# A two-layer encoder with routed experts: expert weights in loads of 1 MB instead of 2 MB, each with its own semaphore and release

### What is the reference?

```python
def hier_moe(h, w_rg, b_rg, w_re, b_re, w_gate, w_up, w_down):
    # 4 groups of 8 experts; the best group, and in it the best 2 experts, for every token
    ...
    y = jnp.zeros_like(t)
    for g in range(N_GROUPS):
        a = jnp.einsum('td,edf->tef', t, w_gate[g])     # d = 1024, f = 256
        u = jnp.einsum('td,edf->tef', t, w_up[g])
        hid = jax.nn.silu(a) * u * comb[:, g, :, None]
        y = y + jnp.einsum('tef,efd->td', hid, w_down[g])
    return y.reshape(B, S, D)
```

### What does the change do?

Each unit is stored and loaded as two halves of 1 MB (128 partitions x 8 KB). Each half has its own landing semaphore for each buffer, and its own count in `freed`. In the gate and up matmuls TensorE waits for a half at each of the eight k steps and gives it back after it. For the down units it waits for both halves, and gives both back at once, where it gave the unit back before.

```diff
--- before.py
+++ after.py
@@ -63,7 +63,7 @@
 NUNIT = 6 * NIT
 BUF = [n % NBUF for n in range(NUNIT)]
 ORDER = (0, 2, 1, 3)
-FREED = NUNIT
+FREED = 2 * NUNIT
 
 
 def held_by(n):
@@ -170,7 +170,7 @@
         for v, w in ((0, g), (1, u)):
             out[:, :, 0:4].reshape(L, NIT, 4, P, 2, 4, 2, F)[:, :, :, :, :, n, v] = w[:, :, e].transpose(0, 1, 2, 4, 3, 5)
         out[:, :, 4:6].reshape(L, NIT, 2, P, 4, 2, 512)[:, :, :, :, n] = d[:, :, e].transpose(0, 1, 4, 3, 2, 5)
-    return out.reshape(L * NIT, 6, P, UNIT)
+    return np.ascontiguousarray(out.reshape(L * NIT, 6, P, 2, UNIT // 2).swapaxes(2, 3))
 
 
 def encoder_kernel(nc, const, x_in, w_in, w_up, w_out, w_units, final_norm, out):
@@ -319,7 +319,7 @@
         "gu_ps", "silu", "hid", "hidT_ps", "hidTa_sb", "hidTb_sb",
         "y_ps", "y_act", "y_dve", "x_act", "x_dve", "out_ready", "out_landed")}
     landed_in = [nc.alloc_semaphore(f"landed_in{n}") for n in range(len(IN_PARTS))]
-    landed = [nc.alloc_semaphore(f"landed_unit{b}") for b in range(NBUF)]
+    landed = [[nc.alloc_semaphore(f"landed_unit{b}_{h}") for h in range(2)] for b in range(NBUF)]
 
 
     x_d = x_in.rearrange("b (t p) d -> p (b t) d", p=P)
@@ -470,27 +470,29 @@
             for tt in range(TT):
                 sp.dma_start(x[:, tt, :], x_d[:, tt, :]).then_inc(s["x_landed"], 16)
 
-            def unit_load(l, n):
-
-                sp.dma_start(ring[:, BUF[n] * UNIT:(BUF[n] + 1) * UNIT], w_units[l * NIT + n // 6, n % 6]).then_inc(landed[BUF[n]], 16)
+            def unit_load(l, n, h):
+
+                at = BUF[n] * UNIT + h * (UNIT // 2)
+                sp.dma_start(ring[:, at:at + UNIT // 2], w_units[l * NIT + n // 6, n % 6, h]).then_inc(landed[BUF[n]][h], 16)
 
             def pass_loads(l, before, first):
 
                 for n in range(NUNIT):
                     held = held_by(n)
-                    if held is None and first:
-                        sp.wait_ge(s["freed_attn"], 4 * l + (1, 1, 1, 1, 1, 2, 3, 3, 4, 3)[BUF[n]])
-                    else:
-                        sp.wait_ge(s["freed"], FREED * before + (last_unit(BUF[n]) + 1 if held is None else FREED + held + 1))
-                        past(sp)
-                    unit_load(l, n)
+                    for h in range(2):
+                        if held is None and first:
+                            sp.wait_ge(s["freed_attn"], 4 * l + (1, 1, 1, 1, 1, 2, 3, 3, 4, 3)[BUF[n]])
+                        else:
+                            sp.wait_ge(s["freed"], FREED * before + (2 * last_unit(BUF[n]) if held is None else FREED + 2 * held) + h + 1)
+                            past(sp)
+                        unit_load(l, n, h)
 
             for l in range(L):
                 before = sp.snap(passes)
 
                 def unit_empty(b):
 
-                    sp.wait_ge(s["freed"], FREED * before + last_unit(b) + 1)
+                    sp.wait_ge(s["freed"], FREED * before + 2 * last_unit(b) + 2)
                     past(sp)
 
                 for n, (k0, k1) in enumerate(IN_PARTS):
@@ -769,16 +771,15 @@
                 with pe.Fori(0, npass):
                     done = pe.snap(passes)
 
-                    def unit_in(n):
-
-                        pe.wait_ge(landed[BUF[n]], unit_landed(n, done))
+                    def unit_in(n, h):
+
+                        pe.wait_ge(landed[BUF[n]][h], unit_landed(n, done))
 
                     def gate_up(i):
 
                         for k in range(KD):
                             n = 6 * i + k // 2
-                            if k % 2 == 0:
-                                unit_in(n)
+                            unit_in(n, k % 2)
                             for j in range(4):
                                 r0, w = (64 * (j % 2), 64) if wide(l, i) else (32 * ORDER[j], 32)
                                 mm = pe.matmul(ps[r0:r0 + w, gu_bank(l, i, j // 2), :].rearrange("p (w f) -> p w f", w=2),
@@ -786,7 +787,7 @@
                                                start=(k == 0), stop=(k == KD - 1))
                                 if wide(l, i) and k == KD - 1 and j == 1:
                                     mm.then_inc(s["gu_ps"], 1)
-                            if k in (1, 3, 5):
+                            if k < KD - 1:
                                 mm.then_inc(s["freed"], 1)
                         mm.then_inc(s["gu_ps"], 1 if wide(l, i) else 2)
 
@@ -800,7 +801,7 @@
                                                start=(which == 0 and c == 0), stop=(c == 1 and which == int(wide(l, i))),
                                                skip_group_check=True)
                                 if i < NIT - 1 and half == 1 and which == c == j == 0:
-                                    mm.then_inc(s["freed"], 1)
+                                    mm.then_inc(s["freed"], 2)
                         if which == int(wide(l, i)):
                             mm.then_inc(s["y_ps"], 1)
 
@@ -837,7 +838,8 @@
 
                         pe.wait_ge(s["gath_sb"], 2 * q + 4)
                         for half in range(2):
-                            unit_in(6 * i + 4 + half)
+                            unit_in(6 * i + 4 + half, 0)
+                            unit_in(6 * i + 4 + half, 1)
                             for which in range(2 if wide(l, i) else 1):
                                 if half == 0:
                                     pe.wait_ge(s["hidTb_sb" if which else "hidTa_sb"], u + 1)
```

### Where does the old version spend its time?

One profiled execution on the slowest core, in us unless ns is written; L12 is line 12 of the kernel. 1 busy time (PEld: TensorE's weight loads), 2 busy tenths in 40 slices (PEclk: granted clock), 3 DMA queues, 4 the chain that ended last, 5 costly groups with the idle time before them and its releaser, 6 DMA issues.

```text
span 769.3 us, 9455 instructions
## 1 busy us (share of the span) xinstructions
PE 672.7 (87%) x3622; PEld 361.8 (47%) x3622; DVE 209.5 (27%) x687; ACT 130.9 (17%) x375; POOL 39.2 (5%) x83
## 2 busy tenths in 40 slices
PE   6999699998999867767799997989799999999874
PEld 4564566455544322323255655654554543444321
DVE  2040776234211110100121338652520211111103
ACT  1021465001100000000102225630010100001001
POOL 2040000000000000000021300000000000000001
PEclk9999999797999999899999999989799999999998
DMA  9920940247999999999993039011889999999992
GB/s 372 431 91 1 376 171 1 109 162 322 430 428 426 427 429 426 428 426 427 424 429 155 1 125 420 3 52 58 368 323 428 427 428 426 427 428 428 426 428 109
DMA packets 18047, 234.57 MB, mean 305 GB/s; under 512 B 2000, under 2 KB 2128, under 8 KB 2768
## 3 DMA queue, kind: packets, MB, share of 16 engines
q1 hardware_dynamic: 17856, 233.87, 72.3%
q10 hardware_dynamic: 144, 0.07, 0.0%
HBM read 232.89 MB, written 1.05 MB: 304 GB/s over the span
## 4 chain that ended last, share of the span: by engine, by line
PE 65%; DMA 21%; DVE 8%; ACT 2%; issue 2%; DVEq 1%; POOLq 1%; SPq 0%; ACTq 0%
DMA ring<-expert_units_dram 21%; PE banks L579 15%; PE banks L784 12%; PE banks L657 8%; PE banks L798 7%; PE banks L546 6%; PE banks L811 6%; PE banks L682 3%; PE banks L609 2%; PE banks L616 1%; PE banks L713 1%; PE banks L536 1%; PE banks L720 1%; ACT ring L926 1%; PE banks L566 1%
## 5 line engine op out<-in xcount | busy, mean ns | idle before, releaser
L784 PE MATMUL banks<-ring,shared 128*32 128x512 f32 (+1 forms) x1024 | 143.5, 624 | 24.8 <-DMA ring<-expert_units_dram 24.4
L579 PE MATMUL banks<-ring 128*128 128x384 f32 (+2 forms) x320 | 112.7, 512 | 0.0
L784 PEld LDWEIGHTS banks<-ring,shared 128*32 128x32 f32 (+1 forms) x1024 | 38.7, 117 | 116.1 <-issue 74.7
L798 PE MATMUL banks<-ring,shared 128*32 128x512 f32 (+1 forms) x512 | 71.3, 607 | 21.3 <-DMA ring<-expert_units_dram 13.6
L579 PEld LDWEIGHTS banks<-ring 128*128 128x128 f32 x320 | 60.5, 190 | 49.4 <-issue 29.2
L657 PE MATMUL banks<-ring 128*128 128x512 f32 x128 | 62.5, 632 | 0.0
L1376 DVE SCALAR_TENSOR_TENSOR shared<-shared,cc,banks 128x256 f32<-128x256 f32 x19 | 9.1, 481 | 166.1 <-ACT shared L966 166.1
L798 PEld LDWEIGHTS banks<-ring,shared 128*32 128x32 f32 (+1 forms) x512 | 19.4, 115 | 61.6 <-issue 37.1
L546 PEld LDWEIGHTS banks<-shared,x 128*128 128x128 f32 x320 | 40.7, 203 | 13.0 <-issue 11.5
L546 PE MATMUL banks<-shared,x 128*128 128x128 f32 x320 | 42.1, 289 | 0.0
L1336 DVE TENSOR_TENSOR shared<-banks,cst 128x512 f32<-128x512 f32 x36 | 24.9, 692 | 62.4 <-PE banks L546 62.1
(11 more groups left out here) (189 smaller groups left out, 617.9 us busy)
## 6 DMA issues: line engine op xcount, KB each, us to landing
ring<-expert_units_dram SPq DMA_DIRECT2D x96, 2048.0 KB, 26.1
ring<-in_w_in_dram SPq DMA_DIRECT2D x16, 1040.0 KB, 25.2
ring<-in_w_out_dram SPq DMA_DIRECT2D x4, 2048.0 KB, 31.1
ring<-in_w_up_dram SPq DMA_DIRECT2D x2, 1632.0 KB, 29.8
cst<-const_dram SPq DMA_DIRECT2D x1, 1116.5 KB, 22.8
x<-in_x_dram SPq DMA_DIRECT2D x2, 512.0 KB, 4.3
out_dram<-ring SPq DMA_DIRECT2D x2, 512.0 KB, 2.7
g_fin<-in_final_norm_dram SPq DMA_DIRECT2D x1, 512.0 KB, 33.5
```

The lines of the kernel that those rows point to most:

```text
L579: mm = pe.matmul(ps[:, bank, 0:w], hT[:, k, tt * P:(tt + 1) * P], win[:, k, c0:c0 + w], start=(k == 0), stop=(k == KD - 1))
L784: mm = pe.matmul(ps[r0:r0 + w, gu_bank(l, i, j // 2), :].rearrange("p (w f) -> p w f", w=2), hTg[i % 2][:, k, r0:r0 + w], unit_gu(n)[:, k ...
L798: mm = pe.matmul(ps[r0:r0 + w, 4 + half, :], hidT[which][:, c, r0:r0 + w], unit_down(6 * i + 4 + half)[:, 2 * which + j, c, :], start=(whi ...
```

### How fast was the old version?

| | before |
|---|---|
| median of three runs | 772.95 us (771.42 to 773.64) |
| the profiled execution: its time, and its span | 771.12 us, 769.3 us |
| granted TensorE clock, mean of the span | 0.954 |
| TensorE matmul busy | 672.7 us (87%) |
| VectorE, ScalarE, GpSimd busy | 209.5, 130.9, 39.2 us |
| read from HBM | 232.89 MB |
| expert loads | 96 of 2,048 KB, median 26.1 us from issue to landing |
| chain of waits, share of the span | TensorE 65%, DMA 21% (all of it expert units), VectorE 8% |
| TensorE matmul idle that ended with an expert load | 24.4 us before gate and up (L784), 13.6 us before down (L798) |

### Did it help?

Run time went up by 0.77%.

The changed kernel is slower: 777.45 us, median of six runs (775.21 to 778.32), beside 772.18 us for six runs of the kernel before (769.89 to 773.64). The ratio is 1.0077, 95% interval 1.0061 to 1.0094. The medians lie 5.3 us apart; by the ratio it is 5.9 us (4.7 to 7.3). The forecast was 771.1 us with a range up to 774.4.

The account below looks back on a forecast made before the run. The prediction took the stream of expert weights to bound the expert stages. An earlier stream start in both layers saved 1.8 us and the rate stayed unchanged: 772.95 - 1.8 = 771.1 us, range 768.4 to 774.4 us.

Parts of the forecast that it names:

- The expert parts are bound by the weight stream: Expert stages of both layers: the stream of expert weights sets the time, 426 and 427 GB/s at DMA share 1.00 and 1.01.
- Giving the first half of a unit back after one k step instead of two starts the stream 0.88 us earlier in each layer: Start of each layer's expert stream: first half given back after one of eight k steps, 2 x 0.88 = 1.8 us less.
- The rate stays as it is; half a per cent either way: Expert stream, 2 x 187 us: rate unchanged with 8 KB a partition; half a per cent would be 1.9 us.
- The tail behind the last landing stays: End of each expert stage: down matmuls still wait for both halves of a unit, so the tail is unchanged.
- The strongest way to the other side: a fixed cost for each load, hidden in the opening, 1% of the stream, 774.9 us: Saturated expert stream: fixed cost per load, 3.7 us less the 1.8 gained, 774.9 us; slower by over 0.3% had 0.14.

### Why was the prediction wrong?

The main cause of the measured outcome: with every unit of expert weights stored and loaded as two halves, the weights come in pieces of 8 KB instead of 16 KB (a piece is what lies in one run for one partition), and the measured rates are those of a cost of about 9 ns a piece beside its bytes. The stream that bounds both expert parts fell from 427 to 421 GB/s. With the pieces alone halved, and one load, one semaphore and one release for each 2 MB as before, the kernel took 778.46 us beside 770.89 us; with pieces of 4 KB it took 788.34 us beside 771.32 us.

The forecast had five steps:

- *The expert parts are bound by the weight stream.* Right. The engines stayed at a DMA share of 1.01 before and after, and what changed the rate changed the time: 427 GB/s is 771 to 772 us, 421 GB/s is 777 to 779 us in five kernels that differ in loads, waits, releases and layout, 409 GB/s is 788 us.
- *Giving the first half of a unit back after one k step instead of two starts the stream 0.88 us earlier in each layer.* The mechanism was right, and so was its size where the trace shows it: the first issue came 0.86 us earlier in layer 0. That this takes 1.8 us off the total was not shown: two kernels that differ in this alone took 777.94 (first half given back early) and 778.13 us. In their profiles the last gate and up weights of layer 0 landed 185.31 and 186.13 us after the first gate matmul, so that the 0.8 us were still there at the end of that stream.
- *The rate stays as it is; half a per cent either way.* This is the step that failed. The rate fell by 1.4%. Over 2 x 187 us of stream that is 374 x (427/421 - 1) = 5.3 us, where the forecast put zero. Its evidence was a slice of the opening, from 19.2 to 38.5 us, with 431 GB/s, put down to the input weights, whose pieces are 8 KB long. The 8 input loads are 8.5 MB, 20 us at 428 GB/s from about 5 us on, so that most of that slice belongs to the loads behind them, with pieces of up to 16 KB. Finer windows of the kernel before are the first two lines here; the third is of its layer 1, where the same kind of input loads comes right behind the expert units, in a queue that has been full for long:

```profile
12.00:24.00 12.00, 12.00 (x38) 6.87 (x37) 0.00 (x0) 0.00 (x0) 2.97 (x4) 1.00 1.01 428
24.00:36.00 12.00, 12.00 (x38) 6.91 (x37) 0.66 (x5) 0.00 (x0) 0.00 (x0) 1.00 1.03 434
...
381.00:395.00 14.00, 13.05 (x51) 7.62 (x48) 4.98 (x12) 2.81 (x5) 3.99 (x7) 1.00 1.01 423
```

  In the opening the input weights have 428 GB/s, the loads behind them 434. Even that isn't firm: the changed kernel with whole waits, whose opening is the same, has 430 and 428 GB/s in these two windows. And 434 GB/s against 427 in the long stream, with pieces of the same 16 KB among them, shows that short windows of the opening differ from the stream by more than the 1.4% in question: they couldn't have carried a claim of half a per cent. The third line would have been the better yardstick: the same pieces of 8 KB moved 423 GB/s in the full queue of the kernel before, and 423 or 424 GB/s in this window of the changed kernel and of the four other kernels with expert pieces of 8 KB. It is a hint and no proof, since windows of 14 us in the long streams of 16 KB pieces range from 424 to 430 GB/s. Why the input weights move 428 GB/s in the opening is open, so the cost of a piece is shown for the long streams only.
- *The tail behind the last landing stays.* Not quite. In the profiled execution of the changed kernel, the last gate and up weights landed 2.23 us later in layer 0, and the next layer began 3.83 us later (388.52 for 384.69 us): the gather before the last down matmuls ran at the low clock, 3.78 us for 2.05. In that execution the way from this landing to the next layer took 16.69 us instead of 15.09. But it wasn't what made the kernel slower. With the pieces halved and nothing else, both layers of the profiled execution ended at full clock, the same way took 15.22 us, and the kernel took 778.46 us; with whole waits put back layer 0 ended at full clock, layer 1 not, and it took 777.94 us. Nor does an end at the low clock need waits or releases by halves: a kernel with neither had 0.50 from 370 to 375 us.
- *The strongest way to the other side: a fixed cost for each load, hidden in the opening, 1% of the stream, 774.9 us.* The place was right, the stream's rate; the carrier was wrong, the size too small, and the stated range of 768.4 to 774.4 us left even this out. It is the piece, not the load: one load of 256 pieces and two loads of 128 both move 421 GB/s.

The size of the cost comes from three rates, over 16 engines: 16 KB at 427 GB/s take 614 ns, 8 KB at 421 take 311.3, 4 KB at 409 take 160.2. Two of 8 KB less one of 16 KB are 8.7 ns, two of 4 KB less one of 8 KB 9.1 ns. The rates are read to 1 GB/s, which leaves the first about 1.5 ns either way. A layer has 6,144 more pieces than before, 384 on each engine, which at 8.7 ns is 3.3 us for all 48 units and 2.6 us for the 38 that run in the bound stretch of 187 us (187 / 4.91 us a unit). This adds up from the trace's side as well: with only the pieces halved the expert parts grew by 2.61 us (386.31 less 185.56, for 384.69 less 186.55) and by 2.89 us (763.44 less 554.80, for 757.84 less 552.09).

The Trainium skill ("DMA: Bandwidth & Descriptors", section "Why small descriptors are slow (HBM only)") puts a fixed overhead of about 3 cycles on every packet and works its weight out for 256 B. Here the trend agrees and reaches far up: the measured cost is about 9 ns a piece, still 1.4% between 16 and 8 KB. Whether it is that same overhead, no run shows.

Not settled: some 2 us between what the rate explains and the medians. The rate explains 5.3 us. The changed kernel lost 5.9 us by its ratio (4.7 to 7.3), the kernel with only the pieces halved 7.6 us by its median (5.2 to 10.3 by its interval of 1.0068 to 1.0133), so both intervals hold the 5.3 us, the second only just. In the profiled executions the latter kernel was 5.7 us longer than the kernel before (775.0 for 769.3 us), and 5.5 of these are the two expert parts; the attention of layer 0 was 1.0 us shorter there and that of layer 1 1.1 us longer. So its trace has no further loss in it, and what its median has above that isn't placed. That the changed kernel's earlier start gives part of the loss back is possible, but the intervals overlap and no run shows it in the total.

### What carries over to other kernels?

Where a saturated stream of loads bounds a kernel, finer loads are paid for by the number of contiguous pieces, here already from 16 to 8 KB: work out the additional pieces on each engine x 9 ns for the bound stretch, and set it against what the finer grain gives back once (here 0.9 us a layer against 2.7). A yardstick for a rate must be a window that holds only the loads in question, in a queue as full as the one asked about; a page slice of 19 us that mixes piece lengths can't settle 1%. If halves are wanted for the sake of waits, splitting a unit across loads isn't the expensive part, shortening its rows is. With 128 partitions a load of 1 MB has rows of 8 KB at most, and with 64 partitions, rows of 16 KB, the stream ran at half the rate, so rows of 16 KB need loads of 2 MB here.

### What did the runs show of the hardware?

Loads of 64 partitions ran at half the rate even when the loads for the other 64 stood right behind them in the queue: the kernel with each unit in two such loads, pieces of 16 KB, moved 217 GB/s from 200 to 370 us and took 1162.6 us, where 128 partitions a load move 427 GB/s. The Trainium skill states both halves of this ("SBUF — State Buffer", sections "Door 1: The DMA port swizzle (why `[64,N]` ≈ `[32,N]`)" and "Can I just issue two DMAs to hit both halves?"): partitions 0 to 63 reach only half of the ports, and two loads on the two halves serialize. The runs here agree, by the 217 GB/s.

192 loads of 1 MB and 96 loads of 2 MB, both in pieces of 8 KB, gave the same rate, 421 GB/s, so that 16 more completions for each unit didn't show in the rate.
